# Latent attention: rotated queries of odd token tiles on the other row half, and 64-row products in pairs

## The reference, cut to the stage that changes

There are 512 tokens and 16 heads. A score is the product of the unrotated parts (128 wide) plus the product of the rotated parts (64 wide); all heads share one rotated key.

## Time and profile before

| | before |
|---|---|
| time, median of 3 runs | 2478.35 us (2472.52 to 2480.12) |
| time of the profiled execution | 2478.79 us |
| its span | 2477.0 us |
| TensorE matmul busy | 2405.0 us, 97% |
| VectorE busy | 1597.3 us, 64% |
| ScalarE busy | 1082.1 us, 44% |
| GpSimd busy | 538.6 us, 22% |
| chain that ended last | PE 80%, DVE 11%, ACT 3%, DMA 3% |

### The profile page before, as it was taken

How to read it: one execution, slowest core, us unless ns; L and a number is a source line. 1 busy time by engine, 2 the same in 40 slices (tenths; PEclk the granted TensorE clock), 3 DMA queues, 4 the chain that set the end, 5 groups by cost and what they waited for, 6 DMA issues and landing times.

```text
span 2477.0 us, 37683 instructions
## 1 busy us (share of the span) xinstructions
PE 2405.0 (97%) x15732; PEld 2007.7 (81%) x15732; DVE 1597.3 (64%) x2232; ACT 1082.1 (44%) x1623; POOL 538.6 (22%) x190
## 2 busy tenths in 40 slices
PE   7998988999999999999999999999999999999999
PEld 7747875798989888789898978999877778777776
DVE  6578767796868785378675672666507536666505
ACT  6653544362524435445343442323434335455533
POOL 1321103100000344520000043332142443111132
PEclk9999999999999999999999999999999999999999
DMA  7222354135354342124332332221222322111121
GB/s 292 85 94 63 77 136 165 68 120 187 120 179 162 128 161 106 52 100 145 121 109 95 111 123 85 81 72 69 78 101 85 105 87 103 64 56 69 60 98 56
DMA packets 94409, 264.25 MB, mean 107 GB/s; under 512 B 55200, under 2 KB 55840, under 8 KB 69280
## 3 DMA queue, kind: packets, MB, share of 16 engines
q1 hardware_dynamic: 91936, 253.46, 29.5%
q10 hardware_dynamic: 2304, 8.39, 1.0%
HBM read 256.05 MB, written 5.78 MB: 106 GB/s over the span
## 4 chain that ended last, share of the span: by engine, by line
PE 80%; DVE 11%; ACT 3%; DMA 3%; issue 2%; POOL 1%; SPq 0%; DVEq 0%; ACTq 0%; POOLq 0%
PE bank L356 15%; PE bank L358 14%; PE bank L357 14%; PE bank L2579 5%; PE bank L2581 5%; PE bank L2582 5%; PE bank L289 2%; PE bank L287 2%; PE bank L288 2%; DVE q_rope L4667 1%; PE bank L4439 1%; PE bank L4116 1%; POOL ring_low L387 1%; PE bank L265 1%; PE bank L266 1%
## 5 line engine op out<-in xcount | busy, mean ns | idle before, releaser
L387 POOL TENSOR_TENSOR ring_low<-ring,w_high 128x2048 fp32r<-128x2048 f32 (+1 forms) x102 | 463.5, 4544 | 1696.6 <-ACT w_high L377 1696.6
L377 ACT ACTIVATE w_high<-ring 128x2048 fp32r<-128x2048 f32 (+1 forms) x134 | 246.2, 1842 | 266.7 <-PE bank L358 255.1
L356 PE MATMUL bank<-h_high,w_high 128*128 128x512 f32 (+1 forms) x576 | 231.1, 401 | 1.2 <-POOL ring_low L387 1.2
L358 PE MATMUL bank<-h_high,ring_low 128*128 128x512 f32 (+1 forms) x576 | 228.3, 396 | 0.0
L357 PE MATMUL bank<-h_low,w_high 128*128 128x512 f32 (+1 forms) x576 | 227.3, 395 | 0.0
L356 PE MATMUL bank<-z_high,w_high 128*128 128x512 f32 x380 | 151.4, 398 | 5.1 <-DVE z_low L4621 1.5
L358 PE MATMUL bank<-z_high,ring_low 128*128 128x512 f32 x380 | 150.6, 396 | 0.0
L357 PE MATMUL bank<-z_low,w_high 128*128 128x512 f32 x380 | 149.9, 395 | 0.0
L356 PE MATMUL bank<-hidden_high,w_high 128*128 128x512 f32 x352 | 139.6, 397 | 0.0
L358 PE MATMUL bank<-hidden_high,ring_low 128*128 128x512 f32 x352 | 139.6, 396 | 0.0
L357 PE MATMUL bank<-hidden_low,w_high 128*128 128x512 f32 x352 | 138.6, 394 | 0.0
(11 more groups left out here) (560 smaller groups left out, 6508.2 us busy)
## 6 DMA issues: line engine op xcount, KB each, us to landing
ring<-in_stream SPq DMA_DIRECT2D x186, 1024.0 KB, 4.8
ada_slot<-in_ada_next SPq DMA_DIRECT2D x40, 512.0 KB, 4.0
ada_slot<-in_gains SPq DMA_DIRECT2D x17, 512.0 KB, 4.4
ada_slot<-in_first SPq DMA_DIRECT2D x16, 512.0 KB, 4.8
scale_weights<-in_first SPq DMA_DIRECT2D x4, 1024.0 KB, 22.7
inverse<-scratch_inverse SPq DMA_DIRECT2D x32, 128.0 KB, 3.1
x_res<-in_x SPq DMA_DIRECT2D x2, 1024.0 KB, 9.2
w_first<-in_first SPq DMA_DIRECT2D x2, 1024.0 KB, 16.9
```

The costliest lines, as they stand in the source:

```text
L356: pe.matmul(out, w_high[:, k, cols], x_high, start=start, stop=False)
L358: return pe.matmul(out, w_low[:, k, cols], x_high, start=False, stop=stop)
L377: act.activation(self.high_buf[:, b % 2, 0:cols], self.c.ring[:, b % SLOTS, 0:cols], ACT.Copy)\
L387: pool.tensor_tensor(self.c.ring_low[:, b % SLOTS, 0:cols], self.c.ring[:, b % SLOTS, 0:cols], self.high_buf[:, b % 2, 0:cols].bitcast(F32 ...
```

```diff
--- before.py
+++ after.py
@@ -4333,10 +4333,10 @@
     k_raw, k_rounded, k_rope = Step(chip, "mla_k_raw", 1), Step(chip, "mla_k_rounded", 1), Step(chip, "mla_k_rope", 1)
     turned = Step(chip, "mla_turned", 5 + 4 * 4)
     q_raw, q_rounded = Step(chip, "mla_q_raw", 2 * 4), Step(chip, "mla_q_rounded", 2 * 4)
-    q_rope_high, q_rope_low = Step(chip, "mla_q_rope_high", 8 * 4), Step(chip, "mla_q_rope_low", 8 * 4)
+    q_rope_high, q_rope_low = Step(chip, "mla_q_rope_high", 16 * 4), Step(chip, "mla_q_rope_low", 16 * 4)
     raised, raised_rest = Step(chip, "mla_raised", 4 * 12), Step(chip, "mla_raised_rest", 4 * 8)
     up_mm = Step(chip, "mla_up_mm", 4 * 7)
-    s_mm = Step(chip, "mla_scores", H * ST)
+    s_mm = [Step(chip, f"mla_scores{n}", H * ST // 2) for n in range(2)]
     masked, top = (Step(chip, "mla_" + n, H * ST) for n in ("masked", "max"))
     ex, inv, soft = (Step(chip, "mla_" + n, H * ST) for n in ("exp", "inverse", "softmax"))
     t_mm, t_copy = Step(chip, "mla_t_mm", H * ST), Step(chip, "mla_t_copy", H * ST)
@@ -4355,6 +4355,15 @@
         return slice(AT[i], AT[i] + WIDE[i])
 
     TURNS = (0, 1, 3, 2)
+
+    def rope_rows(rows, g, odd):
+        return qr[rows, g, :].rearrange("p (b c t) -> p b c t", c=2, t=P)[:, :, odd, :]
+
+    def turned_rows(t, rows, m, odd):
+        return t[rows, m, :].rearrange("p (b c t) -> p b c t", c=2, t=P)[:, :, odd, :]
+
+    def score_place(j):
+        return chip.bank[4 + j][:, 0:(j + 1) * P], slice(0, (j + 1) * P)
 
     def turned_place(hd, i):
 
@@ -4417,12 +4426,17 @@
                 for j in range(ST):
                     if hd:
                         pe.wait_ge(ex.sem, ex.of((hd - 1) * ST + j))
-                    out, keys = chip.bank[4 + j][:, 0:(j + 1) * P], slice(0, (j + 1) * P)
+                    out, keys = score_place(j)
                     pe.matmul(out, qn_high[:, a, tok(j)], kn_high[:, a, keys], start=True, stop=False)
                     pe.matmul(out, qn_high[:, a, tok(j)], kn_low[:, a, keys], start=False, stop=False)
                     pe.matmul(out, qn_low[:, a, tok(j)], kn_high[:, a, keys], start=False, stop=False)
                     pe.matmul(out, qr[:, a, tok(j)], kr_high[:, keys], start=False, stop=False)
-                    pe.matmul(out, qr[:, a, tok(j)], kr_low[:, keys], start=False, stop=True).then_inc(s_mm.sem, 1)
+                    if j % 2:
+                        for i in (j - 1, j):
+                            out, keys = score_place(i)
+                            half = slice(64 * (i % 2), 64 * (i % 2) + 64)
+                            pe.matmul(out, qr[half, a, tok(i)], kr_low[half, keys], start=False, stop=True)\
+                              .then_inc(s_mm[i % 2].sem, 1)
 
             def values(hd):
                 for i in TURNS:
@@ -4443,8 +4457,8 @@
             for n in range(6):
                 up_tile(n)
             pe.wait_ge(raised.sem, raised.of(12 * qt + 7))
-            pe.wait_ge(q_rope_high.sem, q_rope_high.of(8 * qt + 7))
-            pe.wait_ge(q_rope_low.sem, q_rope_low.of(8 * qt + 7))
+            pe.wait_ge(q_rope_high.sem, q_rope_high.of(16 * qt + 15))
+            pe.wait_ge(q_rope_low.sem, q_rope_low.of(16 * qt + 15))
             pe.wait_ge(k_rope.sem, k_rope.of(0))
             pe.wait_ge(raised_rest.sem, raised_rest.of(8 * qt + 7))
             scores(4 * qt)
@@ -4519,8 +4533,11 @@
                 if n in (1, 2):
                     half = n - 1
                     for g in range(4):
-                        act.activation(qr[32 * half:32 * half + 32, g, :], turn[32 * g:32 * g + 32, 2 * half, :],
-                                       ACT.Copy).then_inc(q_rope_high.sem, 1)
+                        rows = slice(32 * g, 32 * g + 32)
+                        for odd in range(2):
+                            to = slice(64 * odd + 32 * half, 64 * odd + 32 * half + 32)
+                            act.activation(rope_rows(to, g, odd), turned_rows(turn, rows, 2 * half, odd), ACT.Copy)\
+                               .then_inc(q_rope_high.sem, 1)
 
             def raise_tile(n):
                 g = u + 3 + n // 2
@@ -4664,9 +4681,11 @@
             def rope_low(half, g):
                 rows = slice(32 * g, 32 * g + 32)
                 dve.wait_ge(q_rounded.sem, q_rounded.of(2 * qt + half))
-                dve.tensor_tensor(qr[64 + 32 * half:96 + 32 * half, g, :], turn[rows, 2 * half, :],
-                                  turn_high[rows, 2 * half + 1, :].bitcast(F32), ALU.subtract)\
-                   .then_inc(q_rope_low.sem, 1)
+                for odd in range(2):
+                    to = slice(64 * (1 - odd) + 32 * half, 64 * (1 - odd) + 32 * half + 32)
+                    dve.tensor_tensor(rope_rows(to, g, odd), turned_rows(turn, rows, 2 * half, odd),
+                                      turned_rows(turn_high, rows, 2 * half + 1, odd).bitcast(F32), ALU.subtract)\
+                       .then_inc(q_rope_low.sem, 1)
 
             rest(0)
             rest(1)
@@ -4687,7 +4706,7 @@
                     col = 4 * (hd % 4) + j
                     w = (j + 1) * P
                     s = chip.bank[4 + j]
-                    dve.wait_ge(s_mm.sem, s_mm.of(n))
+                    dve.wait_ge(s_mm[j % 2].sem, s_mm[j % 2].of(n // 2))
                     dve.tensor_tensor(s[:, j * P:w], s[:, j * P:w], chip.k("later"), ALU.add)\
                        .then_inc(masked.sem, 1)
                     dve.wait_ge(masked.sem, masked.of(n))
```

## The result

The changed kernel takes 2495.68 us (median of 4 runs, 2489.99 to 2497.41) against 2478.16 us before (median of 4 runs): a ratio of 1.0066, 95% interval 1.0048 to 1.0083. It is slower by 17.5 us, 0.7%.

What follows compares the result with a forecast made beforehand. VectorE was taken to bound the query preparation and TensorE the head loop. 5.6 us more for preparation less 2.5 us for products gave 3 us up: 2481 us, range 2475 to 2488, within 0.3% at 0.74.

Steps and rivals of the forecast that it cites:

- the preparation: While a quarter's queries are prepared: halved, doubled VectorE differences add 1.4 us a quarter, 5.6 us in four.
- the term for the products: Head loop, last score products: 64-row pairs running together save 2.9 to 4.6 us over 16 heads, nothing if queued; counted 2.5.
- the best case named: Head loop: the 64-row products of each pair run at the same time, saving up to 4.6 us over 16 heads.
- its worst case: Head loop: the 64-row products of a pair only queue, which saves nothing.
- The way named for a slower outcome: Head loop: pairs do not overlap, 128 half products cost 0.05 us more each; with 5.6 us, 2490 us; slower 0.20.
- The two parts: Query preparation, per quarter: six extra differences before TensorE's wait, 1.2 us; two behind it, 0.4 us, may partly count.
- VectorE sets TensorE's start there: Query preparation: TensorE idles 0.58 us behind VectorE, so nothing hides extra VectorE work ahead of that wait.
- the later masks of the even tiles: Head loop: scores of even tiles come later, but TensorE works on values meanwhile; charged nothing.

Runs made afterwards that it cites:

- the second timing: The changed kernel, unaltered, timed in more runs beside the kernel before: 2490.85 us against 2477.41, ratio 1.0056.

## Why the prediction was wrong

The forecast was no change, 2481 us, by 5.6 us more for the preparation less 2.5 us for the products. The kernel became 13.4 to 17.5 us slower.

**The main cause** is that the 64-row products made TensorE slower instead of faster. Of the 13.1 us by which the four quarters grew, 7.4 us come from them: with the 64-row pairs alone, and the roundings left whole, the quarters grew by 7.4 us and the kernel by 6.2 us (0.22%, interval 0.09 to 0.35%). As long as all products have 128 rows, the trace shows the load of the next weights beginning with the product ahead (in the kernel before both at 2106.74 us), so it is hidden. Where a 64-row product follows, its weights are loaded only when it starts, and the same happens on the way back: the pair started 0.32 us after a product that otherwise makes way after 0.23, its own load lay open, and the 128-row products behind it were late by up to 0.11 us. With both products of a pair on one row half, where nothing overlaps, this cost 12.0 us, 0.37 us for each of 32 pairs, and that is the price of a change there and back in this kernel. With all four 64-row products of a head behind each other, so with half as many changes, the kernel was within the noise of the one before (2478.9 us against 2476.9). The other 5.7 us of the 13.1 are the preparation, which was forecast. The Trainium skill, TensorEngine Tiling (Array Packing), section Tiling Modes, says that a change of the tiling mode drains TensorE. The late starts of the pair and of the product behind it (0.32 and 0.42 us) fit that, but no run here shows the drain itself: the ends of products in a trace are modelled.

**The step that failed** is the term for the products, put at a gain between nothing and 4.6 us and counted as 2.5. Its mechanism was right as far as it went: the two products of a pair do run together, and moving them onto one row half took 4.6 us more, just the best case named. But the term had no cost for leaving and entering the 128-row form, so its worst case, that the pairs only queue, was set at zero, where the true sum was a loss of 12.0 and a gain of 4.6. In the trace of before this stretch has only 128-row products, but another stage of that trace goes over from 128 rows to 64, and shows the break:

```profile
953.58 0.39 PE L357 MATMUL bank<-h_low,w_high 128*128 128x512 f32 x1
953.58 0.19 PEld L358 LDWEIGHTS bank<-h_high,ring_low 128*128 128x128 f32 x1
953.81 0.40 PE L358 MATMUL bank<-h_high,ring_low 128*128 128x512 f32 x1
...
954.13 2.06 PEld L3202 LDWEIGHTS bank<-qk 64*128 64x128 f32 x14 [0.36 <-issue]
954.14 2.46 PE L3202 MATMUL bank<-qk 64*128 64x128 f32 x14
```

The first 64-row product starts 0.33 us after the product ahead instead of 0.23, and its load begins only with it. So a part of the cost, the late start of 0.10 us and a load that lies open, could have been read before the change was made.

The way named for a slower outcome had a turnaround cost, but only 0.05 us for each product and of 128 products; there are 64, and each bears 0.19 us. That its total, 2490 us, lies near the 2490.85 us of the second timing is luck: it left out the overlap, which took 4.6 us back, and put the turnaround at 6.4 us where it cost 12.0.

**What was right.** The preparation was put at 1.4 us a quarter, 5.6 us in all. It measured 1.42 us: from the first difference to the first product that waits for it 10.26 us became 11.32, and from there to the scores 5.99 became 6.35. The two parts, 1.06 and 0.36 us, had been put at 1.2 and about 0.2, so it is in part luck that the sum fits this closely. With the products on 128 rows again and all else of the change kept, the kernel was 5.7 us slower than before (0.26%, interval 0.12 to 0.39%). That VectorE sets TensorE's start there, with no slack, was read rightly. So was that the later masks of the even tiles cost nothing: in that same kernel, which keeps the new order, the scores of a head took 3.23 us on average, as before.

**What lies outside.** The first four runs gave 17.5 us, more runs 13.4. The intervals of both (11.9 to 20.6 us and 9.7 to 17.8 us) hold the 13.1 us that the traces show in the four quarters, and the part ahead of them varied by up to 10 us between traces of the same instructions, so the rest is put down to that spread.

## What to carry to other kernels

Before small-row products are packed side by side, count how often the row count changes in TensorE's stream: here a change there and back cost 0.37 us, the overlap of a pair gave 0.11 or 0.18 us, and two changes in a head lost where one came out even. So gather products of one form behind each other, as far as their results can wait. Even so nothing was won here, and the exchange of the halves that the products need would still cost its 5.7 us; the two together were not run. Look too whether another stage of the same trace already goes over to the form that you plan, and read the price there. And work that is added on the engine which another waits for counts in full, even where it is only the fixed part of small operations: six VectorE operations cut in two held TensorE up by 1.06 us a quarter.

## What the runs showed of the hardware

- A load of weights that is hidden behind a running product is not hidden over a change of the row count: in 128-row products load and preceding product began together (2106.74 us for both), in the 64-row pairs load and own product began together (2115.09 us). Another stage of the kernel before shows the same (954.13 us).
- Two 64-row products on different row halves, of 384 and 512 columns, held TensorE for 0.42 us, loads included (0.18 us for the two together); on the same half for 0.61 us.
- The order in which a bank's products are interleaved with those of another bank made no difference that the trace shows: the scores of a head took 3.23 us on average either way.
